# Dilated attention: transposes, scores and weighing of a head pair gathered into three stretches, and the sums of the third query-key unit in the values' second bank

**Profiler page.** One profiled execution on the slowest core, in us unless ns is written; L12 is line 12 of the kernel. 1 busy time (PEld: TensorE's weight loads), 2 busy tenths in 40 slices (PEclk: granted clock), 3 DMA queues, 4 the chain that ended last, 5 costly groups with the idle time before them and its releaser, 6 DMA issues.

```text
span 1990.8 us, 35228 instructions
## 1 busy us (share of the span) xinstructions
PE 1934.1 (97%) x14576; PEld 1663.5 (84%) x14584; DVE 1422.2 (71%) x2082; ACT 1005.7 (51%) x1181; POOL 38.1 (2%) x58
## 2 busy tenths in 40 slices
PE   9999999999999999999999989999999999989998
PEld 7999977777996777788899877888888899778887
DVE  5656556788886778777865867777777756857776
ACT  4444446576675667544452725444544444535443
POOL 1000000000000000000000010000000000100000
PEclk9999999999999999999999999999999999999999
DMA  7555516788233679555554113555455553104552
GB/s 266 175 171 166 186 72 234 274 319 335 95 136 129 235 281 359 201 190 190 190 191 170 47 63 127 189 188 190 179 186 185 185 193 141 65 9 180 184 185 110
DMA packets 41579, 356.88 MB, mean 179 GB/s; under 512 B 4831, under 2 KB 4975, under 8 KB 7631
## 3 DMA queue, kind: packets, MB, share of 16 engines
q1 hardware_dynamic: 38720, 341.83, 46.4%
q0 software_dynamic: 2736, 13.27, 2.4%
HBM read 353.90 MB, written 1.18 MB: 178 GB/s over the span
## 4 chain that ended last, share of the span: by engine, by line
PE 81%; DVE 8%; ACT 5%; DMA 2%; issue 1%; DVEq 1%; SPq 0%; ACTq 0%; POOL 0%; POOLq 0%
PE psum L487 16%; PE psum L488 15%; PE psum L489 15%; PE psum L960 14%; PE psum L962 7%; DVE ring_lo L501 2%; PE psum L3028 2%; DMA ring<-moe_w 1%; DVE ring_lo L1194 1%; ACT ring_hi L495 1%; ACT ring_hi L1189 1%; PE psum L1482 1%; PE psum L2719 1%; PE psum L787 0%; PE psum L1432 0%
## 5 line engine op out<-in xcount | busy, mean ns | idle before, releaser
L960 PE MATMUL psum<-xT_both,ring_hi 128*128 128x512 f32 x1344 | 475.5, 395 | 1.6 <-DVE xT_both L558 1.6
L501 DVE TENSOR_TENSOR ring_lo<-ring,ring_hi 128x3072 fp32r<-128x3072 f32 (+1 forms) x118 | 391.8, 3320 | 76.8 <-ACT ring_hi L495 76.3
L962 PE MATMUL psum<-xT_both,ring_lo 128*128 128x256 f32 x1344 | 377.8, 281 | 0.0
L495 ACT CAST ring_hi<-ring 128x3072 fp32r<-128x3072 f32 (+1 forms) x118 | 321.0, 2722 | 74.2 <-DMA ring<-mix_w 73.5
L960 PEld LDWEIGHTS psum<-xT_both,ring_hi 128*128 128x128 f32 x1344 | 252.5, 188 | 60.4 <-issue 2.5
L489 PE MATMUL psum<-xT_both,ring_lo 128*128 128x256 f32 x960 | 270.0, 281 | 0.0
L962 PEld LDWEIGHTS psum<-xT_both,ring_lo 128*128 128x128 f32 x1344 | 254.7, 189 | 3.1
L1194 DVE TENSOR_TENSOR ring_lo<-ring,ring_hi 128x2048 fp32r<-128x2048 f32 x86 | 195.7, 2288 | 47.6 <-ACT ring_hi L1189 47.6
L1012 ACT COPY scratch<-psum 128x512 f32<-128x512 f32 x84 | 49.3, 587 | 275.3 <-PE psum L962 275.1
L489 PEld LDWEIGHTS psum<-xT_both,ring_lo 128*128 128x128 f32 x960 | 180.6, 188 | 0.0
L1189 ACT CAST ring_hi<-ring 128x2048 fp32r<-128x2048 f32 x86 | 162.6, 1905 | 17.5 <-DMA ring<-moe_w 17.1
(11 more groups left out here) (509 smaller groups left out, 3717.5 us busy)
## 6 DMA issues: line engine op xcount, KB each, us to landing
ring<-ff_w SPq DMA_DIRECT2D x88, 1536.0 KB, 6.3
ring<-moe_w SPq DMA_DIRECT2D x94, 1024.0 KB, 6.7
ring<-mix_w SPq DMA_DIRECT2D x20, 1536.0 KB, 6.5
ring<-dil_qk SPq DMA_DIRECT2D x23, 1024.0 KB, 4.9
ring<-proj_w SPq DMA_DIRECT2D x16, 1024.0 KB, 4.8
ring<-dil_v SPq DMA_DIRECT2D x8, 1536.0 KB, 6.4
ring<-sb_w SPq DMA_DIRECT2D x8, 1536.0 KB, 7.5
rowv<-row_vectors POOLq DMA_DIRECT2D x4, 1024.0 KB, 6.1
```

The lines of the kernel that those rows point to most:

```text
L495: nc.scalar.copy(ring_hi[:, s, 0:floats], ring[:, s, 0:floats]).then_inc(high_ready, 1)
L501: nc.vector.tensor_tensor(ring_lo[:, s, 0:floats], ring[:, s, 0:floats], ring_hi[:, s, 0:floats].bitcast(F32), ALU.subtract).then_inc(low_ ...
L960: nc.tensor.matmul(psum[:, bank, :].rearrange("p (w n) -> p w n", w=2), ring_hi[:, s, cols], xT_both[:, :, k, :], start=(k == 0), stop=False)
L962: last = nc.tensor.matmul(psum[:, bank, 0:SEQ], ring_lo[:, s, cols], xT_hi[:, k, :], start=False, stop=(k == KC - 1))
```

**Timings so far.**

| what | value |
|---|---|
| time, median of 3 runs (lowest, highest) | 1994.77 us (1994.12, 1994.88) |
| the profiled execution's own time | 1992.43 us |
| its span | 1990.8 us |
| TensorE matmul busy | 1934.1 us (97%) |
| VectorE busy | 1422.2 us (71%) |
| ScalarE busy | 1005.7 us (51%) |
| granted TensorE clock, mean | 0.997 |
| TensorE's longest waits for another engine from 30 to 340 us | 2.0, 1.4, 1.1, 1.1, 0.8 us, each in total, of one or two waits |

**Computes.**

```python
DILATED_PAIRS = ((128, 1), (512, 4), (2048, 16))
...
def mixer_dilated(x, w_in, w_out, table):
    proj = x @ w_in
    gw = 3 * ATTN_WIDTH
    outs, lses = [], []
    for g, (window, dilation) in enumerate(DILATED_PAIRS):
        q, k, v = [split_heads(t, N_HEADS) for t in jnp.split(proj[..., g * gw:(g + 1) * gw], 3, axis=-1)]
        o, lse = dilated_group(q, k, v, table, window, dilation)
        outs.append(o)
        lses.append(lse)
    wts = jax.nn.softmax(jnp.stack(lses), axis=0)
    o = jnp.einsum('gbhs,gbhsd->bhsd', wts, jnp.stack(outs).astype(jnp.float32))
    return merge_heads(o.astype(x.dtype)) @ w_out
```

**Modification.**

`turn_probs` of unit 1 moves ahead of the scores of units 2 and 3; both value tiles follow without a break; `turn_probs` of units 2 and 3 and `weigh` of tile 0 come together after them; query-key units 1 and 2 then follow without a break, the third with its sums in bank 4 (value tile 1's bank), so it waits for the copies of the values instead of the copy of unit 1. VectorE and ScalarE take their work in the new order. The last pair's order on TensorE stays.

```diff
         def qk_bank(p, g):
-            return 2 if isinstance(p, int) and p == 0 and g == 1 else 0
+            if isinstance(p, int) and p == 0:
+                return 2 if g == 1 else 0
+            return 4 if g == 2 else 0
...
-                if not isinstance(p, int) or p or g == 2:
-                    pe.wait_ge(qk_copied, 3 * p + (g if not isinstance(p, int) or p else 1))
+                if not isinstance(p, int) or p:
+                    pe.wait_ge(*((v_copied, TILES * p + TILES) if g == 2 else (qk_copied, 3 * p + g)))
+                elif g == 2:
+                    pe.wait_ge(qk_copied, 1)
...
                 scores(p, 0, par); qk(0)
-                turn_probs(p, 0, par); scores(p, 2, par); vv(0)
-                turn_probs(p, 1, par); vv(1)
-                turn_probs(p, 2, par); qk(1)
-                weigh(p, 0, par); turn_probs(p, 3, par); qk(2)
+                turn_probs(p, 0, par); turn_probs(p, 1, par); scores(p, 2, par); vv(0); vv(1)
+                turn_probs(p, 2, par); turn_probs(p, 3, par); weigh(p, 0, par); qk(1); qk(2)
                 weigh(p, 1, par)
...
-                biased_max(p, 2, par); biased_max(p, 3, par); vv(0)
-                normalise(p, 2, par); vv(1); normalise(p, 3, par); more and split(p + 1, 2)
+                biased_max(p, 2, par); biased_max(p, 3, par)
+                normalise(p, 2, par); normalise(p, 3, par); vv(0); more and split(p + 1, 2); vv(1)
...
-                take_probs(p, 0, par, end); exps(p, 2, par); exps(p, 3, par); take_probs(p, 1, par, end)
+                take_probs(p, 0, par, end); take_probs(p, 1, par, end); exps(p, 2, par); exps(p, 3, par)
```

**Predicted.** The prediction took TensorE, busy 97% of the span, as the bound. With no products added or removed and no long new wait, it allowed 0.7 us for 14 removed breaks, giving 1994.0 us, range 1991.4 to 1996.2.

**After the run.** New time over old: 1.0024, so close to no change.

The changed kernel takes 1997.81 us, the median of 11 runs (1996.69 to 2000.80). The kernel before, run beside it and earlier, takes 1993.22 us (11 runs, 1990.92 to 1998.08). The ratio is 1.0024, 95% interval 1.0017 to 1.0031: slower by 3.4 to 6.2 us, about 4.8 us. The predicted 1994.0 us and its range up to 1996.2 us are missed.

A forecast was written before the change was run, and what follows sets the result against it.

The forecast's parts named there:

- I see no wait long enough: TensorE waits on other engines: none long enough expected; unit 1 normalised 2.5 us ahead of its turn, bank 4 free in time.
- The price named for the slower side: Later second unit delays ScalarE's cast, VectorE's subtraction, then copies or maxima: 0.6 us in each of seven pairs, 1998.9 us.
- what a break costs: TensorE's break between projections and plain products: three transposes at 0.11 us each, 0.33 us, fill it; itself no price.
- The allowance: Gain on TensorE from removing 14 breaks: 0.05 us each, 0.7 us together; at most 0.17 us each, 2.4 us.

**Why the prediction was wrong.**

The prediction held the change for neutral: 1994.0 us, range 1991.4 to 1996.2, with a chance of 0.86 for a difference under 0.2%. It came out 4.8 us slower than the kernel before (ratio 1.0024, interval 1.0017 to 1.0031).

**The main cause.** It lies where the attention ends: the new order at the last two pairs alone made the stage, from the first pair's first scores to the last pair's last weighing, 2.85 us longer in the trace, of the changed kernel's 4.29 us, and the kernel 1.0012 times as long (1.0001 to 1.0024). The change puts the turn of unit 3 and the weighing of tile 0 ahead of the second query-key unit. In the last pair's projections that unit's ring slot is the one into which the second unit of the output weights is loaded. The load is issued 5.55 us ahead of the final weighing of the pair before the last, for 6.85 us before; its cast on ScalarE and its subtraction on VectorE stand in those engines' orders ahead of the last pair's copies, and TensorE waits 0.85 us before the last scores and 1.94 us, for 1.43, before the out-projection. Just behind that pause the granted clock falls to its lower level, from 263.5 to 266.9 us, which no trace with the old order at that place shows there, and the first twelve products of the out-projection take 1.55 us longer. The waits come to 1.43 us of the stage and their cause is shown below; what brings the clock down is not. With the old order put back there alone the stage was 2.94 us shorter than in the changed kernel, and the kernel came to 1.0009 (0.9999 to 1.0019) of the time before.

**The step that failed: "I see no wait long enough."** The prediction asked whether the new order makes TensorE wait, and answered so. The waits were examined for the repeated pairs, where they are indeed absent (unit 1 normalised 3.1 us ahead of its turn). The hand-over to the next stage, the out-projection, was not: there the ring slots hold other weights, whose conversion is done by the same two engines in a different place of their order. The price named for the slower side, 0.6 us in each of seven pairs, had the right mechanism (a later second unit delays a cast, a subtraction and a copy) but in the wrong place: it acts once. It put the time at 1998.9 us, near the measured 1997.81; that nearness is luck. Moving the one weighing back behind the second unit, in that pair alone, took the 0.85 us wait away and brought the ratio to 1.0012 (1.0003 to 1.0021). Putting ScalarE's copy of the last unit ahead of the cast also took that wait away, and made the other pause 4.26 us, ratio 1.0028: the delay moves from one engine's order to the other's. Not all of the 0.51 us by which the second pause grew need be the order's: with the old order put back at the end it was 1.70 us, and with the bank alone changed 1.58 us, for 1.43 us in the kernel before.

**The clock was left out of the sum.** The traces tell when it was low between the last pair's first scores and its last weighing: in all five with the new order at that pair and at most one pause filled (the changed kernel, the new order there alone, one pause filled, the copy ahead of the cast, one weighing later), and in none of the three with the old order there (the kernel before, the old order put back there, and the bank alone changed, where it fell at 272.92 us, during the last weighing). Filling both pauses with matmuls of zeros kept it full in the one trace taken (the last pair 14.51 us for 16.33), but the timed runs of that kernel were no faster than the changed one's (ratio 1.0024 for both), and filling the first pause alone did not hold it: the clock fell behind a remaining pause of 1.57 us. With the old order it did not fall behind one of 1.70 us, so the length of that pause does not decide it. One trace stands for each kernel, and the timed executions do not separate the orders: the granted clock of the whole kernel, averaged over them, was 0.9957 in the changed kernel and 0.9958 with the old order put back at the last two pairs, 0.9961 with the new order there alone, and 0.9964 and 0.9969 in the kernel before (35 and 26 executions); one stretch of 3.41 us at the lower level is worth 0.0009. So the traces show the low clock with the new order at that pair; that it comes in every execution is not shown, and what brings it down stays open. The Trainium skill, page "TensorE: Matmul & The Clock Gate", section "What's actually happening", says that a gate sets the engine's clock by how busy it has lately been, with 1.2 and 2.4 GHz as its two states. The trace agrees on the two levels: products of 512 columns start 0.43 us apart from 264.16 us on, at a granted clock of 0.50, and 0.23 us apart in the kernel before, at 1.00. By the Trainium skill, the same page, section "Back-to-back issue gap", 512 columns at the lower level would be 0.427 us, an estimate that the measured step matches.

**Term: what a break costs.** The prediction read from the trace that a lone turn (the three transposes of one unit's probabilities between projections) costs its three transposes and nothing more, and allowed 0.7 us of gain for 14 breaks all the same. The reading held, the allowance did not show: a turn takes 0.32 us inside a gathered stretch, 0.32 us alone, and the fastest pairs take 30.91 us in the new order and 30.88 in the old. There was nothing to gain that these traces show.

**A loss that nobody forecast.** The first query-key unit, from the second to the last of its 48 products, takes 5.62 us instead of 5.42 in five of the seven pairs of the changed kernel, and in one of seven before. The first pair is longer by 0.36 us (32.52 for 32.16). With the old order back at the end the slow units are four and the first pair is as long as in the changed kernel; 0.60 and 0.36 us make up most of the 1.35 us that the stage stays longer than before. The bank is not the reason: with the bank changed alone it was one in seven again and the time was the same (ratio 1.0000, 0.9991 to 1.0009). That leaves the order; what in it sets the rate, and whether it does in every execution, is open.

The stage's loss of 4.29 us in the trace is thus: 0.92 us ahead of the last scores, 0.51 us of the longer second pause, 1.55 us of low clock, 0.80 us of four more slow units and 0.36 us in the first pair; 0.15 us are left over. Behind the stage the profiled execution of the changed kernel loses another 2.4 us on the kernel before, with a further half-clock stretch from 1686.9 to 1690.3 us; such stretches are in three more of the traces, one of them with the old order at the end, so it is not put down to the change.

**What to carry to other kernels.**

When an order is changed in a repeated body, follow the first and the last repetition on their own: a ring slot that comes free later there may hold the next stage's weights, and their conversion sits in the in-order queues ahead of copies that the last repetition needs. Before gathering small products, measure what a break between them and the large ones costs; here two orders of the same three transposes took the same 0.32 us. Where the matrix engine is near its limit, look at the granted clock around every place at which a new wait arises: in the trace here the fall cost three times the growth of the pause ahead of it (1.55 us for 0.51), and a sum of waits alone would have missed it. And where one trace shows a gain of 1.8 us that ten timed executions do not, the gain is not shown.

**What was unexpected of the hardware.**

A stretch of 48 fp32r products of 256 columns has two steady rates at full clock. The rate holds through the whole stretch and changes only between stretches. TensorE's timeline at the second and the last product of the same unit, in the kernel before:

```profile
229.91 0.28 PE L488 MATMUL psum<-xT_both,dil_hi 128*128 128x256 f32 x1
...
235.34 0.28 PE L489 MATMUL psum<-xT_both,ring_lo 128*128 128x256 f32 x1
```

and in the changed kernel:

```profile
229.29 0.28 PE L488 MATMUL psum<-xT_both,dil_hi 128*128 128x256 f32 x1
...
234.91 0.28 PE L489 MATMUL psum<-xT_both,ring_lo 128*128 128x256 f32 x1
```

That is 5.43 and 5.62 us over 46 steps, 118 and 122 ns each on average, at a granted clock of 1.00 in both. Among these pairs only the first unit, behind the scores (products with 64 rows), shows the slower rate, and not in every pair: the second and third units run at the faster one in every trace.

The clock fell or held behind pauses of nearly the same length. With the pause ahead of the last scores filled, TensorE was busy for 3.20 of the 4.93 us up to the fall at 263.4 us, with one pause of 1.57 us among them, and with one weighing later, where the pause was 1.84 us, it was busy for 3.39 of the 5.23 us up to the fall at 264.9 us. With the old order put back at the last two pairs a pause of 1.70 us passed at full clock, TensorE being busy for 3.46 of the 5.16 us from the same weighing on.
